# Modulation pieces spread over four head pairs, and four places each for the sample's cached keys and values

**Trace summary.** How to read it: one execution, slowest core, us unless ns; L and a number is a source line. 1 busy time by engine, 2 the same in 40 slices (tenths; PEclk the granted TensorE clock), 3 DMA queues, 4 the chain that set the end, 5 groups by cost and what they waited for, 6 DMA issues and landing times. The chain is left out here.

```text
span 2171.4 us, 30487 instructions
## 1 busy us (share of the span) xinstructions
PE 2042.4 (94%) x11897; PEld 1746.7 (80%) x11897; DVE 1315.9 (61%) x1777; ACT 1068.4 (49%) x1402; POOL 374.9 (17%) x282
## 2 busy tenths in 40 slices
PE   5998999999977899999999999899899999999996
PEld 2887887887745699989999999888688888888872
DVE  3522555665553345556344354467799888888885
ACT  3422444443333345665333333221677787788774
POOL 1000000000001121212011001132113222222215
PEclk8999999999988899999999999999899999999998
DMA  7313121113367411115445477433899999999986
GB/s 254 105 63 101 61 60 52 56 60 124 115 201 258 132 42 41 32 49 153 137 138 169 138 215 184 151 119 120 298 373 380 375 376 388 380 388 388 384 330 273
DMA packets 247540, 415.95 MB, mean 192 GB/s; under 512 B 23687, under 2 KB 187271, under 8 KB 221810
## 3 DMA queue, kind: packets, MB, share of 16 engines
q1 hardware_dynamic: 234546, 383.43, 51.2%
q0 software_dynamic: 10944, 24.01, 3.0%
q10 hardware_dynamic: 1920, 6.70, 0.8%
HBM read 382.65 MB, written 45.66 MB: 197 GB/s over the span
## 5 line engine op out<-in xcount | busy, mean ns | idle before, releaser
L418 DVE TENSOR_TENSOR ew_lo<-region,ew_hi 128x2048 fp32r<-128x2048 f32 x192 | 432.0, 2286 | 22.8 <-ACT ew_hi L2259 22.1
L2259 ACT ACTIVATE ew_hi<-region 128x2048 fp32r<-128x2048 f32 x192 | 368.1, 1919 | 115.5 <-DMA region<-in_w 113.1
L418 DVE TENSOR_TENSOR wm_lo<-weights,wm_hi 128x1024 fp32r<-128x1024 f32 x91 | 124.9, 1374 | 143.9 <-ACT wm_hi L1366 143.2
L2779 PE MATMUL PS<-ew_lo,xT_hi 128*128 128x512 f32 x512 | 202.2, 395 | 6.3 <-issue 5.2
L2781 PE MATMUL PS<-ew_hi,xT_hi 128*128 128x512 f32 x512 | 199.8, 390 | 0.0
L2780 PE MATMUL PS<-ew_hi,xT_lo 128*128 128x512 f32 x512 | 199.4, 389 | 0.0
L1521 DVE CUSTOM_DVE_ANT_0 region<-PS,region 128x896 f32<-128x896 f32 (+7 forms) x128 | 91.9, 755 | 135.2 <-PE PS L1781 134.7
L1366 ACT ACTIVATE wm_hi<-weights 128x1024 fp32r<-128x1024 f32 x92 | 97.1, 1057 | 129.7 <-DMA weights<-in_w_pa 69.9
L1238 ACT ACTIVATE region<-region,small 128x896 f32<-128x896 f32 (+7 forms) x128 | 98.6, 771 | 98.8 <-DVE small L1521 98.8
L425 PE MATMUL PS<-h_lo,wx_hi 128*128 128x384 f32 x384 | 133.8, 348 | 3.1 <-POOL wx_lo L418 3.1
L427 PE MATMUL PS<-h_hi,wx_hi 128*128 128x384 f32 x384 | 129.5, 337 | 0.0
(11 more groups left out here) (440 smaller groups left out, 4875.5 us busy)
## 6 DMA issues: line engine op xcount, KB each, us to landing
region<-in_w SPq DMA_DIRECT2D x192, 1024.0 KB, 7.7
weights<-in_w_gate SPq DMA_DIRECT2D x46, 512.0 KB, 3.9
region<-in_w_mod SPq DMA_DIRECT2D x20, 1024.0 KB, 7.5
weights<-in_w_in SPq DMA_DIRECT2D x36, 512.0 KB, 4.0
weights<-in_w_pb SPq DMA_DIRECT2D x24, 512.0 KB, 3.7
weights<-in_w_pa SPq DMA_DIRECT2D x24, 512.0 KB, 3.6
region<-F_d SPq DMA_DIRECT2D x16, 512.0 KB, 6.0
weights<-in_cache_k SPq DMA_DIRECT2D x8, 1024.0 KB, 8.2
```

What stands on the lines that cost most here:

```text
L418: return eng.tensor_tensor(lo, x, hi.bitcast(F32), ALU.subtract)
L2259: act(ewh[w], ew[w], ACT.Copy).then_inc(sem(f"eu_hi{w}"), 1)
L2779: mm(out, lh(c), ewl[u][:, c, :], start=first and c == 0, stop=False)
```

**Timings so far.**

| | before |
|---|---|
| median of 3 executions | 2171.72 us (2166.29 to 2179.03) |
| profiled execution, its time / its span | 2173.07 us / 2171.4 us |
| PE busy | 2042.4 us, 94% of the span |
| DVE / ACT / POOL busy | 1315.9 / 1068.4 / 374.9 us |
| DMA moved | 415.95 MB, mean 192 GB/s |
| granted PE clock, mean | 0.976 of full speed |

**Computes.**

```python
mod = jax.nn.silu(c) @ p['w_mod'] + p['b_mod']          # D_MODEL 1024 -> 6 * 1024
sh1, sc1, g1, sh2, sc2, g2 = jnp.split(mod, 6, axis=-1)
h = modulate(rms_norm(x, p['norm1']), sh1, sc1)
q, k, v, fl, xb, gb = jnp.split(h @ p['w_in'], SPLITS, axis=-1)
...
k_all = jnp.concatenate([k_past, k], axis=1)            # sample: 256 cached + 16 new rows
v_all = jnp.concatenate([v_past, v], axis=1)
s = jnp.einsum('bqhd,bkhd->bhqk', qblk, k_all) * scale  # 16 heads of 64
s = s + (fq[..., :, None] - Fk[:, :, None, :])          # cumulated log forget gates
p = jax.nn.softmax(jnp.where(k_pos <= q_pos, s, -inf), axis=-1)
o = jnp.einsum('bhqk,bkhd->bqhd', p, v_all)
...
x = x + g1 * (mix @ p['w_out'])                         # then the experts, with sh2, sc2, g2
```

**Patch.** The 16 modulation pieces are spread as four in each of pairs four to seven, in four accumulation sets instead of three, and their weights are loaded in the same pattern one pair earlier. Cached keys and values get four places each: four in the buffer that held all of them before (`WR`), two in the modulation buffers once their last pieces are used, and two in further dead columns of `vtok`, whose rows are split into pieces of 512 (places 4 and 5) and 256 elements (places 6 and 7). Each 1 MB load is issued in two halves. Keys of samples 1 and 2 and values of samples 1 and 2 are issued during pairs six and seven, those of sample 3 when the prompt's results are stored, and the new values of a sample on a semaphore of their own. `qbd` is zeroed earlier, the first recurrent panels are loaded earlier, and ACT splits them ahead of the last sample's output copies.

```diff
         mod_v = [vtok[:, 4 * s:4 * s + 4, 0:512] for s in range(2)]
-        mrow = [view(mixtmp, (2 + NT) * P + 1024 * (1 - k), 512) for k in range(2)]
+        mrow = [view(mixtmp, (2 + NT) * P + 1024, 512), sb("mrow1", [P, 512])[:]]
         mn, ls, rl = small[:, 16:32], small[:, 32:48], small[:, 48:64]
...
-        kc = [view(WR, 4096 * j, 2, D) for j in range(2)]
-        vc = [view(WR, 4096 * j + 2048, 2, D) for j in range(2)]
+        cache_at = [view(WR, 2048 * j, 2, D) for j in range(4)]
+        cache_at += [v.rearrange("p (t x) n -> p t x n", t=2) for v in mod_v + [vtok[:, 0:PT_, 512 + 256 * j:768 + 256 * j] for j in range(2)]]
+        key_place, value_place = (0, 4, 6, 3), (1, 5, 2, 7)
+
+        def cached(n, k, c):
+
+            v = cache_at[n]
+            if len(v.shape) == 3:
+                return v[:, k, c * P:(c + 1) * P]
+            x, o_ = divmod(c * P, v.shape[3])
+            return v[:, k, x, o_:o_ + P]
+
+        def cache_in(e, n, rows_, name):
+
+            v, r = cache_at[n], rows_.rearrange("(t p) h d -> p t (h d)", p=P)
+            for k in range(2):
+                half = r[:, k, :] if len(v.shape) == 3 else r[:, k, :].rearrange("p (x n) -> p x n", x=v.shape[2])
+                e.dma_start(v[:, k], half).then_inc(sem(name), 16)
         kcT = [view(R4, CH * LK * j, CH, LK) for j in range(2)]
...
         sS = [view(R4, 2 * CH * LK + 2 * D + 4 * LK + 2 * LK * j, 2, LK) for j in range(2)]
-        qbd = [view(R4, 2 * CH * LK + 2 * D + 8 * LK + 256 * j, CH, 32) for j in range(2)]
+        qbd = [view(R4, 2 * CH * LK + 2 * D + 8 * LK + P + 256 * j, CH, 32) for j in range(2)]
         PTs = [view(mixtmp, 768 * j, 2, 3, P) for j in range(2)]
...
-        MOD_SETS = ((0, 4, 1, 0), (4, 8, 1, 0), (8, 16, 7, 1))
+        MOD_FROM = CH - 4
+        MOD_SETS = ((0, 4, 1, 0), (4, 8, 1, 0), (8, 12, 1, 1), (12, 16, 7, 1))
         mod_at = {}
-        for p in (CH - 3, CH - 2):
-            u, w = 4 * (p - CH + 3), p * PER_PAIR + 4
+        for p in range(MOD_FROM, CH - 1):
+            u, w = 4 * (p - MOD_FROM), p * PER_PAIR + 4
             mod_at[w, "s"], mod_at[w, "b"] = (u, u + 1), (u + 2, u + 3)
-        last_mods = ((8,), (9, 10), (11, 12), (13,), (14, 15))
-        for r, us in enumerate(last_mods):
-            w = (CH - 1) * PER_PAIR + r
-            mod_at[w, "m"], mod_at[w, "b"] = us[:1], us[1:]
+        w = (CH - 1) * PER_PAIR
+        mod_at[w, "m"], mod_at[w, "b"], mod_at[w + 1, "b"], mod_at[w + 2, "b"] = (12,), (13,), (14,), (15,)
         mod_done = {u1 - 1: n for n, (_, u1, _, _) in enumerate(MOD_SETS)}
...
                 def sample_keys(b):
-                    if b >= 2:
-                        e.wait_ge(sem("kc_ps"), 2 * b - 2)
-                    e.dma_start(kc[b % 2], a["cache_k"][0, b].rearrange("(t p) h d -> p t (h d)", p=P)).then_inc(sem(f"sk_in{b % 2}"), 16)
+                    if b >= 4:
+                        e.wait_ge(sem("kc_ps"), 2 * b - 6)
+                    cache_in(e, key_place[b % 4], a["cache_k"][0, b], f"sk_in{b % 4}")
...
                 def sample_values(b):
+                    if b >= 4:
+                        e.wait_ge(sem("spv"), b - 3)
+                    cache_in(e, value_place[b % 4], a["cache_v"][0, b], f"sv_in{b % 4}")
+
+                def sample_values_new(b):
                     if b >= 2:
                         e.wait_ge(sem("spv"), b - 1)
-                    e.dma_start(vc[b % 2], a["cache_v"][0, b].rearrange("(t p) h d -> p t (h d)", p=P)).then_inc(sem(f"sv_in{b % 2}"), 16)
-                    e.dma_start(v16[b % 2], v_s[0, b].rearrange("t h d -> t (h d)")).then_inc(sem(f"sv_in{b % 2}"), 16)
+                    e.dma_start(v16[b % 2], v_s[0, b].rearrange("t h d -> t (h d)")).then_inc(sem(f"s16_in{b % 2}"), 16)
...
                     if p == CH - 1:
-                        mod_weights(10)
-                        mod_weights(11)
+                        mod_weights(14)
+                        mod_weights(15)
                     rows_out(p, 0)
...
                         pair_weights(p + 2, False)
+                    if p == CH - 2:
+                        sample_keys(2)
                     if p == CH - 1:
-                        mod_weights(12)
-                        mod_weights(13)
+                        e.wait_ge(sem("modv_mm"), 15)
+                        sample_keys(1)
+                        e.wait_ge(sem("modv_mm"), 16)
+                        sample_values(1)
                     rows_out(p, 1)
-                    if p >= CH - 3:
-                        mod_weights({CH - 3: 2, CH - 2: 6, CH - 1: 14}[p])
-                        mod_weights({CH - 3: 3, CH - 2: 7, CH - 1: 15}[p])
+                    if MOD_FROM <= p < CH - 1:
+                        mod_weights(4 * (p - MOD_FROM) + 2)
+                        mod_weights(4 * (p - MOD_FROM) + 3)
                     rows_out(p, 2)
-                    if p == CH - 3 or p == CH - 2:
-                        mod_weights(4 + 4 * (p - CH + 3))
-                        mod_weights(5 + 4 * (p - CH + 3))
+                    if MOD_FROM <= p < CH - 1:
+                        mod_weights(4 * (p - MOD_FROM) + 4)
+                        mod_weights(4 * (p - MOD_FROM) + 5)
                     if p + 2 < CH:
...
                         sample_sums(0)
-                        sample_keys(1)
+                        sample_values(2)
+                        sample_sums(1)
+                        sample_values_new(1)
                     rows_out(p, 3)
-                    if p == CH - 4:
+                    if p == MOD_FROM - 1:
                         mod_rows_in(0)
...
                         mod_weights(1)
+                    if p == MOD_FROM:
+                        mod_rows_in(1)
                     if p == CH - 2:
...
                         sample_values(0)
-                        mod_rows_in(1)
-                sample_sums(1)
+                        sample_values_new(0)
                 e.wait_ge(sem("k_out"), CH * 32)
...
                     e.wait_ge(sem(f"oa_st{s}"), CH * 2 * 16)
-                sample_values(1)
-                for t in range(-2, DB - 2):
+                sample_keys(3)
+                sample_values(3)
+                sample_keys(4)
+                sample_keys(5)
+                sample_sums(2)
+                for t in range(DB - 2):
+                    if t + 6 < DB:
+                        sample_keys(t + 6)
+                    if t + 3 < DB:
+                        sample_sums(t + 3)
                     if t + 4 < DB:
-                        sample_keys(t + 4)
-                    if 2 <= t + 3 < DB:
-                        sample_sums(t + 3)
-                    if t >= 0:
-                        sample_values(t + 2)
+                        sample_values(t + 4)
+                    sample_values_new(t + 2)
...
                                         a[nm][0, bass.ds((i * 2 + j) * 2 + q, 1)].rearrange("a c d -> (a c) d")).then_inc(sem(f"bw_in{j}"), 16)
-                e.wait_ge(sem("spv"), DB - 1)
+                e.wait_ge(sem("kc_ps"), 2 * DB - 6)
+                e.wait_ge(sem("spv"), DB - 3)
                 panels(None)
...
                 for k in range(2):
-                    e.wait_ge(sem("modv_row"), k + 2)
+                    e.wait_ge(sem("modv_row"), 2 * k + 2)
                     for q in range(4):
                         e.dma_start(mod_d[:, 2 * D * (k + 1) + 512 * q:2 * D * (k + 1) + 512 * (q + 1)], mrow[k][32 * q:32 * q + NC_, :]).then_inc(sem("mod_st"), 16)
-                e.wait_ge(sem("ot_ev"), GS)
-                e.wait_ge(sem("k_out"), CH * 32)
+                e.wait_ge(sem("pv_mm"), GS - 2)
                 for j in range(2):
...
                     e.wait_ge(sem("qbd"), 3 * b + 2)
+                    if b == 0:
+                        e.wait_ge(sem("ot_ev"), GS)
+                        e.wait_ge(sem("k_out"), CH * 32)
                     e.tensor_copy(kcT[j][:, :, PAST:LK], kTs[:, :, cols]).then_inc(sem("qbd"), 1)
...
                         exps(t + 1, 1)
-                put_values(DB - 1)
...
                     split_x(k, 0)
+                put_values(DB - 1)
                 put_o(DB - 1)
...
                         e.wait_ge(sem("k_ev"), p * G3)
-                        if p >= CH - 2:
-                            e.wait_ge(sem("modv_row"), p - CH + 3)
+                        if p > MOD_FROM:
+                            e.wait_ge(sem("modv_row"), p - MOD_FROM)
                     for g in tiles(w):
...
                         u0, u1, bank, _ = next(x for x in MOD_SETS if u < x[1])
-                        if u == CH:
+                        if u == u0 and bank == 7:
                             e.wait_ge(sem("k_ev"), (CH - 1) * G3)
...
                 def turn_cache(b):
-                    e.wait_ge(sem(f"sk_in{b % 2}"), b // 2 * 16 + 16)
+                    e.wait_ge(sem(f"sk_in{b % 4}"), b // 4 * 32 + 32)
                     if b:
...
```

(7 more changed lines are left out.)

**Estimate beforehand.** Pairs four to six were taken as bound by PE, the sample stage by arriving cache pieces. About 1 us net from the modulation pieces plus 12 of waits, 3 of clock and 2 for the panel made 18 us: 2153 us, between 2141 and 2166.

**Effect.** Faster: a run takes 0.57% less time than it did.

The changed kernel takes 2160.39 us (median of 10, 2154.78 to 2173.84) against 2174.4 us of the kernel before in the same comparison (10 runs, 2166.19 to 2179.56). The ratio is 0.9943 with a 95% interval of 0.9922 to 0.9963: faster by 0.57%, or about 12.4 us (the quotient of the two medians alone is 0.9936, 14.0 us).

What follows compares the result with a forecast made beforehand.

Steps and rivals of the forecast that it cites:

- 1 into the modulation pieces: Pairs four to seven: 5 us gained in the last pair, about 1 us net of the 3.8 us added earlier.
- The price in the earlier pairs: Earlier, full pair: four modulation pieces moved into it add 3.8 us, at 1.92 us per two pieces.
- The last pair's term: Last pair of heads: loses about 3.8 us PE work and most of 9.6 us waits; softmax shows, so 5 us counted.
- The sample stage's term: Sample attention: 12 of 13.4 us of waits, 3 us of clock and 2 us for the first recurrent panel go.
- The 2 us: First recurrent panel, behind the samples: it may be loaded earlier, which gains 2 us.
- The 3 us: Sample stage: PE's clock, which waiting had cost, gives back 3 us.
- let them run ahead: Sample stage: four places let cache loads run ahead, so 12 of 13.4 us of waits go.
- 52 us of transfer fit into a stage of 64: Sample stage: 3 MB landing earlier takes 10 of 62 us of transfer, leaving 52 in about 64 us.
- The strongest way to a slower kernel: Cache loads: 1 or 2 KB pieces delay each pair some 2 us, 3.8 us stay: 2185 us; chance 0.04 slower by over 0.5%.

**Why the total came out near the forecast, and its two parts did not.**

The forecast was 2153 us, 18 us less than before, in a range of 2141 to 2166; 2160.39 us lies in it. But it had put 17 of the 18 us into the sample stage and 1 into the modulation pieces. By the stretches, the pieces brought 8.4 us (12.3 in the last pair, less 3.9 in pairs four to six) and the sample stage 3.6. One term was much too large and the other too small, and that the total still came near was luck. Nor is the gain clear of the 0.5% for which the prediction gave a chance of 0.77: the interval runs from 0.37 to 0.78%.

**The main cause of the gain is that the last pair no longer waits for modulation weights.** PE waited 9.6 us for them before and 0.7 us after, and the last pair went from 56.0 to 43.7 us. With the pieces spread and the old cache places kept, the last pair took 44.7 us and the kernel's ratio was 0.995 (0.9928 to 0.9973); the whole change has 0.9943 (0.9922 to 0.9963).

**The price in the earlier pairs was right.** The prediction took two pieces' 1.92 us twice, 3.8 us, on a PE that is busy throughout. Pairs four and five together went from 115.5 to 119.5 us, and to between 118.9 and 120.3 us in all nine kernels with the pieces spread.

**The last pair's term was mis-sized: 5 us counted, 12.3 measured.** The prediction named what leaves the pair, some 3.8 us of PE work and most of 9.6 us of load waits. The step that failed was to let the softmax on DVE and ACT take back all but 5 us of this. It does show, but took back less: PE's waits for DVE's copies of the probabilities went from 3.0 to 6.7 us, 3.7 more. The load waits fell by 8.9 us, so idle time fell by about 8.9 - 3.7 = 5.2 us, and PE was busy 7.1 us less (43.2 to 36.1 us). Four pieces of about 1 us each are the larger part of that, clock is the rest: granted were 0.78 from 605.6 to 620 us and 0.88 from 620 to 661.6 us before, and 0.89 over the last pair after. The wait before, then the pair before (two rows), after, and after with the matmuls of four pieces put back without loads:

```profile
PE PS L1804 <- DVE region L1547: 3.0, 6, 1.1
```

```profile
core 0: us, PE busy (x) PEld busy (x) DVE busy (x) ACT busy (x) POOL busy (x), PEclk, DMA share, GB/s
605.60:620.00 14.40, 14.03 (x101) 8.30 (x101) 7.92 (x17) 4.61 (x11) 0.00 (x0) 0.78 0.83 265
620.00:661.60 41.60, 29.19 (x236) 17.10 (x233) 18.93 (x62) 13.53 (x41) 2.05 (x4) 0.88 0.47 160
610.00:653.70 43.70, 36.10 (x302) 23.18 (x302) 26.76 (x78) 18.25 (x50) 3.18 (x8) 0.89 0.54 180
607.00:650.40 43.40, 37.95 (x334) 23.04 (x334) 26.92 (x78) 18.26 (x50) 3.18 (x8) 0.92 0.56 188
```

With these matmuls the pair stayed at 43.4 us, at a granted clock of 0.92. So the 7.1 us are how the gain appears in PE's time, not its cause: the moved work in itself was worth nothing that the profiles show, and what the pair gained came with the loads that PE no longer waits for. This is by elimination, as no run took the loads alone away. The size is less sure than the cause. In the changed kernel and six variants with the same code up to the end of this pair it took 43.7 to 47.4 us, at granted clocks of 0.82 to 0.89; against the one profile of the kernel before that is a gain of 8.6 to 12.3 us, more than the 5 counted in any of them.

**The sample stage's term failed: 17 us counted, 3.6 measured.** It was made of 12 us of waits, 3 of clock and 2 for the first recurrent panel. The 2 us did come, as that wait fell from 3.1 to 1.0 us:

```profile
PE PS L425 <- POOL wx_lo L418: 3.1, 1, 3.1
```

The 3 us show in this profile's PE busy time, which went from 53.1 to 49.9 us in the stage at a mean granted clock of 0.90, then 0.93; in six variants of the changed kernel's transfers it was 50.4 to 53.8, so this part is not secure. The step that failed was that four places "let them run ahead" and that 12 of 13.4 us of waits go. Waits for transfers were 11.1 us for keys and 2.3 us for new values before. After they were 0.2 and 1.5 us and 11.6 us for a softmax that stood behind the forget sums of one sample, 13.3 us again, and PE's idle time in the stage only went from 20.8 to 20.4 us. Keys and values ran ahead, but all transfers go through one queue, and the sums of 0.27 MB were issued behind 4 MB of them: they were used 13.3 us after their issue, as soon as DVE, which was waiting, had them. With their issue moved ahead of the 4 MB they took at most 4.2 us, and with 3.1 MB ahead of them 11.8 us.

The Trainium skill (DMA: Bandwidth & Descriptors, section on queues, rings and completion order) states that each DMA engine consumes the descriptors of a queue's ring in ring order. The trace agrees, with 13.3 us for the sums behind 4 MB and at most 4.2 us ahead of them.

The prediction also used a mean: 52 us of transfer fit into a stage of 64. The stage is not even. In the changed kernel its DMA engines were at 0.97 from 662 to 680 us, when PE needed data, and at 0.54 from 692 to 724 us.

**No single limit that was tried explains the stage, and how short it could be stays open.** With the sums of sample 2 issued first it took 68.3 us, the wait passing to the sums of sample 3. With everything in the order in which it is wanted it took 68.4 us, with 8.5 us of waits for keys: the DMA engines were near a share of 1.0 around the longest of them, at 0.77 over the whole stage, and the queue stood 18.7 us (650 to 730 us) for places of forget sums. With 4.4 MB of values left out it took 69.1 us, since the sums still stood behind keys. With both it took 66.3 us. With three transfers ahead of the wait for the prompt's stores, in the order in which things are wanted, it took 70.0 us: the queue then stood for 12.2 us until DVE had freed the place of the next sums, and the DMA engines fell to a share of 0.20. Order in the queue, the rate of the bytes, and the times at which the queue stands each showed where another was eased. No run here removed all three, and each length is from one profile.

**The strongest way to a slower kernel did not happen.** It was that rows split into 1 and 2 KB would slow the transfers. From 662 to 680 us the changed kernel moved 311 GB/s at a share of 0.97; from 684 to 704 us the kernel before, with whole rows, moved 310 GB/s at 0.99:

```profile
684.00:704.00 20.00, 18.38 (x273) 12.18 (x268) 9.26 (x29) 11.03 (x28) 2.61 (x9) 1.00 0.99 310
```

**What to carry to other kernels.**

More buffers only remove a wait if whatever is wanted next is also next in the queue: list every transfer of a turn, the small ones too, with the time at which it is wanted and what frees its place, before giving the large ones a longer lead. Where an engine waits for a load inside another stage's work, count what its wait does to the whole stretch, the clock and the engines behind it, and not only the idle time in the table of waits. And a total that lands in its range can hide two terms that are wrong in opposite directions, so compare the stretches.

**What had not been expected of the hardware.**

Transfers in small rows kept their rate. From 660 to 682 us of the kernel after, 2290 of 3687 packets were under 2 KB, and the full part of it, from 662 to 680 us, went at 311 GB/s; from 684 to 704 us of the kernel before, 144 of 1817 packets were, and it went at 310 GB/s. Each is one stretch of one profile.

More PE work made a stretch no longer: with 16 zero matmuls put into the last pair, which took 3.8 us, PE was busy 37.95 us instead of 36.10 and the pair took 43.4 us instead of 43.7. The granted clock was 0.92, against 0.82 to 0.89 in the seven kernels without them.
